# Gate projection in four column groups, a later wait for the samples' sums, and the experts' combine as three bf16 products

## What was changed

The gate projection puts the product of block k into column group k % 4 of bank 6, with its weights widened to 32 columns (zeros beyond the 8 gates), so that four groups are accumulated side by side. ScalarE copies the four partial sums out, and one more product with stack4 adds them up; the products that need the gates come one tile of the input projection later. The weights' tile lies in mixT now, is cleared by GpSimd first, and its DMA waits for that.

An expert's rows are held as three bf16 parts r = 0, 1, 2 (the rounded row, the rounded rest, and what is left of it). ScalarE writes the first part, VectorE the rest and the other two, and a combine is three bf16 products per row half, added up in the bank. The bias rows ahead of the first expert are split by GpSimd in eight steps, and the loop of TensorE waits for them (`ln1_in` 49). VectorE enters its loop after `gates_table` 1, and waits for the samples' rows (`sample_moved` 7) only at the first sample combine.

```diff
--- before.py
+++ after.py
@@ -121,7 +121,8 @@
         mixT = sb("mixT", [P, KD, TOK])
-        wgate = sb("wgate", [P, KD, 2 * HEADS])
+        wgate = mixT[:, :, :].rearrange("p k n -> p (k n)")[:, 0:KD * EXPERTS].rearrange("p (k n) -> p k n", k=KD)
+        gate_parts = mixT[:, :, :].rearrange("p k n -> p (k n)")[:, 512:512 + TOK]
         wpool = sb("wpool", [P, 4, P])
@@ -254,9 +255,11 @@
         mix_flat = mixT[:, :, :].rearrange("p k n -> p (k n)")
-        eout = mix_flat[:, 0:512]
-        hotT = mix_flat[:, 512:512 + 2 * TOK].rearrange("p (b t) -> p b t", b=2)
-        combine_in = mix_flat[:, 0:512 + 2 * TOK]
+        eout = mix_flat[:, 0:768].bitcast(BF16).rearrange("p (r f) -> p r f", r=3)
+        hotT = mix_flat[:, 768:768 + TOK].bitcast(BF16).rearrange("p (b t) -> p b t", b=2)
+        combine_in = mix_flat[:, 0:768 + TOK]
+        first_rows = lnreg[:, D:D + 512]
+        eout_rest = glu[:, :, :].rearrange("p q f -> p (q f)")
         embedded_rows = mix_flat[:, 1088:1088 + D]
@@ -339,7 +342,8 @@
             load_block(0)
-            sp.dma_start(wgate[:, :, :], w_in[0, :, 2560:2568].rearrange("(k p) n -> p k n", p=P))\
+            sp.wait_ge(sem("pool_chain"), 1)
+            sp.dma_start(wgate[:, :, 0:2 * HEADS], w_in[0, :, 2560:2568].rearrange("(k p) n -> p k n", p=P))\
               .then_inc(sem("gate_in"), 16)
@@ -556,13 +560,19 @@
             for k in range(KD):
-                last = pe.matmul(bank[6][0:2 * HEADS, 0:TOK], wgate[:, k, :], xT[:, k, :],
-                                 start=(k == 0), stop=(k == KD - 1))
+                q = k % 4
+                last = pe.matmul(bank[6][32 * q:32 * q + EXPERTS, 0:TOK], wgate[:, k, :], xT[:, k, :],
+                                 start=(k < 4), stop=(k >= 4))
             last.then_inc(sem("gates_ps"), 1)
             project(2)
-
             pe.wait_ge(sem("gates_done"), 1)
             pe.wait_ge(sem("spread_ready"), 1)
+            pe.matmul(bank[6][0:2 * HEADS, 0:TOK], stack4[:, 0:2 * HEADS], gate_parts, start=True, stop=True)\
+              .then_inc(sem("gates_ps"), 1)
+            project(3)
+
+            pe.wait_ge(sem("gates_done"), 2)
+            pe.wait_ge(sem("spread_ready"), 2)
             pe.matmul(bank[5][0:HEADS, 0:SEQ], ident[0:2 * HEADS, HEADS:2 * HEADS], gates[:, 0:SEQ],
@@ -574,7 +584,7 @@
             last.then_inc(sem("hist_ps"), 1)
-            for t in range(3, 6):
+            for t in range(4, 7):
                 project(t)
@@ -590,12 +600,12 @@
                 if i == 0:
-                    pe.wait_ge(sem("gates_done"), 1)
+                    pe.wait_ge(sem("gates_done"), 2)
                 else:
...
                 pe.transpose(bank[6][0:STATES, i * HD:(i + 1) * HD], scol[:, i, :], ident).then_inc(sem("srow_ps"), 1)
-            for t in range(6, 9):
+            for t in range(7, 9):
                 project(t)
@@ -831,16 +841,18 @@
                 if c < 2:
-                    for h in range(2):
-                        half = slice(BLOCK * h, BLOCK * (h + 1))
-                        last = pe.matmul(banks[h][:, :], hotT[half, buffer, c * P:(c + 1) * P], eout[half, :],
-                                         start=True, stop=True)
-                else:
-                    for q in range(4):
+                    for r in range(3):
                         for h in range(2):
                             half = slice(BLOCK * h, BLOCK * (h + 1))
-                            last = pe.matmul(banks[h][32 * q:32 * q + SAMPLES, 0:P], hotT[half, buffer, SEQ:TOK],
-                                             eout[half, q * P:(q + 1) * P], start=True, stop=True)
+                            last = pe.matmul(banks[h][:, :], hotT[half, buffer, c * P:(c + 1) * P], eout[half, r, :],
+                                             start=(r == 0), stop=(r == 2))
+                else:
+                    for r in range(3):
+                        for q in range(4):
+                            for h in range(2):
+                                half = slice(BLOCK * h, BLOCK * (h + 1))
+                                last = pe.matmul(banks[h][32 * q:32 * q + SAMPLES, 0:P], hotT[half, buffer, SEQ:TOK],
+                                                 eout[half, r, q * P:(q + 1) * P], start=(r == 0), stop=(r == 2))
                 last.then_inc(sem("comb_ps"), 1)
@@ -930,7 +942,7 @@
             early_embedding(1, (1,))
-            pe.wait_ge(sem("ln1_in"), 48)
+            pe.wait_ge(sem("ln1_in"), 49)
             pe.wait_ge(sem("passes_ready"), 1)
@@ -1057,18 +1069,19 @@
             dve.wait_ge(sem("cst_in"), 16)
-            more(dve.tensor_copy(before16, cst[:, C_BEFORE:C_BEFORE + P]))
+            step(dve.tensor_copy(before16, cst[:, C_BEFORE:C_BEFORE + P]))
             more(dve.tensor_copy(ones16, ones))
+            step(dve.tensor_reduce(stack4, ident.rearrange("p (q e) -> p e q", q=4), AX.X, ALU.add), "spread_ready")
             more(dve.memset(far_row, FAR))
             more(dve.memset(mask, 0.0))
-            dve.wait_ge(sem("gates_done"), 1)
+            dve.wait_ge(sem("gates_done"), 2)
             step(TT(s_spread.rearrange("g (b h) -> g b h", h=HEADS),
...
             empty_tile(2)
-            dve.wait_ge(sem("gates_ps"), 2)
+            dve.wait_ge(sem("gates_ps"), 3)
             step(dve.tensor_copy(fgate[:, :], bank[5][0:HEADS, 0:SEQ]))
@@ -1169,7 +1182,6 @@
             step(dve.tensor_reduce(scq, qb, AX.X, ALU.add), "scq_ready")
-            step(dve.tensor_reduce(stack4, ident.rearrange("p (q e) -> p e q", q=4), AX.X, ALU.add))
             dve.wait_ge(sem("wr_ready"), 1)
@@ -1403,6 +1415,8 @@
                 dve.wait_ge(sem("comb_ps"), n * 3 + 3)
+                if j == 0:
+                    dve.wait_ge(sem("sample_moved"), 7)
                 accumulate(2, n, (bank[7], bank[4]))
@@ -1423,6 +1437,12 @@
                 dve.wait_ge(sem("comb_read"), n * 3 + 4)
+                dve.wait_ge(sem("out_high"), n + 1)
+                TT(eout_rest, bank[4][:, :], eout[:, 0, :], ALU.subtract).then_inc(sem("out_parts"), 1)
+                dve.wait_ge(sem("out_parts"), n * 2 + 1)
+                dve.tensor_copy(eout[:, 1, :], eout_rest).then_inc(sem("out_parts"), 1)
+                dve.wait_ge(sem("out_parts"), n * 2 + 2)
+                TT(eout[:, 2, :], eout_rest, eout[:, 1, :], ALU.subtract).then_inc(sem("out_done"), 1)
             dve.wait_ge(sem("dve_chain"), counts["dve_chain"])
@@ -1464,7 +1484,7 @@
             npass = dve.value_load(extra[0:1, 0:1], min_val=0, max_val=PASSES - 1) + 1
-            dve.wait_ge(sem("sample_moved"), 7)
+            dve.wait_ge(sem("gates_table"), 1)
             with dve.Fori(0, npass * EXPERTS, STEP) as n:
@@ -1560,6 +1580,8 @@
             act.wait_ge(sem("gates_ps"), 1)
+            act.copy(gate_parts, bank[6][:, 0:TOK]).then_inc(sem("gates_done"), 1)
+            act.wait_ge(sem("gates_ps"), 2)
             act.wait_ge(sem("gate_in"), 48)
@@ -1713,7 +1735,7 @@
             for half in range(2):
-                act.dma_start(eout[BLOCK * half:BLOCK * half + 1, :], ln1_b[0:1, 512 * half:512 * half + 512])\
+                act.dma_start(first_rows[BLOCK * half:BLOCK * half + 1, :], ln1_b[0:1, 512 * half:512 * half + 512])\
                    .then_inc(sem("ln1_in"), 16)
@@ -1737,14 +1759,14 @@
                 act.wait_ge(sem("units_used"), n * UNITS + UNITS)
-                act.copy(eout, bank[4][:, :]).then_inc(sem("out_done"), 1)
+                act.copy(eout[:, 0, :], bank[4][:, :]).then_inc(sem("out_high"), 1)
             act.wait_ge(sem("gathered"), 1)
...
             act.nop().then_inc(sem("out_done"), 1)
-            act.wait_ge(sem("gates_table"), 1)
+            act.wait_ge(sem("gates_table"), 2)
             for q in range(1, 4):
@@ -1828,6 +1850,7 @@
                 pool.wait_ge(sem("pool_chain"), chain[0])
+            step(pool.memset(wgate, 0.0))
             step(pool.memset(window[:, :, 0:16], 0.0))
@@ -1900,6 +1923,15 @@
             step(pool.memset(gate_table[:, :, 0:1], ALPHA))
+            pool.engine_nop().then_inc(sem("gates_table"), 1)
+            pool.wait_ge(sem("ln1_in"), 48)
+            for half in range(2):
+                row = slice(BLOCK * half, BLOCK * half + 1)
+                step(pool.tensor_copy(eout[row, 0, :], first_rows[row, :]))
+                step(pool.tensor_tensor(first_rows[row, :], first_rows[row, :], eout[row, 0, :], ALU.subtract))
+                step(pool.tensor_copy(eout[row, 1, :], first_rows[row, :]))
+                step(pool.tensor_tensor(eout[row, 2, :], first_rows[row, :], eout[row, 1, :], ALU.subtract))
+            pool.engine_nop().then_inc(sem("ln1_in"), 1)
             for i, c in enumerate(ORDER):
```

## What the kernel has to compute

```python
proj = x @ w_in                                   # 1024 -> 2568, the last 8 columns are the gates
u, q, k, v, o, gi, gf = jnp.split(proj, cuts, axis=-1)
ig = gi.astype(F32) + b_i.astype(F32)
lf = jax.nn.log_sigmoid(gf.astype(F32) + b_f.astype(F32))
...
x1 = layer_norm(DN_ALPHA * x + mix, ln1_g, ln1_b)
# moe(x1): for every expert e and each of its tokens
h = xb @ w1[e] + b1[e]
glu = jnp.minimum(h[:, ::2], SWIGLU_LIMIT)
lin = jnp.clip(h[:, 1::2], -SWIGLU_LIMIT, SWIGLU_LIMIT)
a = glu * jax.nn.sigmoid(SWIGLU_ALPHA * glu) * (lin + 1)
out = (a @ w2[e] + b2[e]) * g[:, None]            # added to the token's row
...
x2 = layer_norm(DN_ALPHA * x1 + ff, ln2_g, ln2_b)
y = x2 + jax.nn.sigmoid(x2 @ w_ple_gate) * (p.astype(x2.dtype) @ w_ple)
```

## Where the time went without the edit

| what | value |
|---|---|
| time, median of 3 runs | 1126.58 us (1123.76 to 1128.13) |
| the profiled execution | 1123.24 us, span 1121.4 us |
| PE busy | 1101.8 us (98%) |
| DVE, ACT, POOL busy | 409.7, 165.0, 74.6 us |
| granted TensorE clock | 1.0 throughout |
| DMA | 440.45 MB, mean 393 GB/s |
| chain that ended last | PE 87%, DMA 10%, DVE 1%, issue 1% |

### One profiled run, no edit

One profiled execution on the slowest core, in us unless ns is written; L12 is line 12 of the kernel. 1 busy time (PEld: TensorE's weight loads), 2 busy tenths in 40 slices (PEclk: granted clock), 3 DMA queues, 4 the chain that ended last, 5 costly groups with the idle time before them and its releaser, 6 DMA issues.

```text
span 1121.4 us, 14785 instructions
## 1 busy us (share of the span) xinstructions
PE 1101.8 (98%) x5704; PEld 428.8 (38%) x5704; DVE 409.7 (37%) x875; ACT 165.0 (15%) x309; POOL 74.6 (7%) x101
## 2 busy tenths in 40 slices
PE   7999999999999999999999999999999999999998
PEld 5888433333333333333333333333333333333344
DVE  1657573333333333333333333333333333222255
ACT  1532241001000100010000100010001000100033
POOL 0746510000000000000000000000000000000000
PEclk9999999999999999999999999999999999999999
DMA  9986779999999999999999999999999999999971
GB/s 320 269 352 240 256 280 390 424 429 428 428 428 428 430 428 427 429 428 429 430 428 428 428 428 429 429 428 428 430 428 430 429 427 428 430 427 430 427 285 39
DMA packets 47699, 440.45 MB, mean 393 GB/s; under 512 B 10512, under 2 KB 11788, under 8 KB 22741
## 3 DMA queue, kind: packets, MB, share of 16 engines
q1 hardware_dynamic: 46489, 436.94, 93.9%
q0 software_dynamic: 896, 2.66, 0.7%
q10 hardware_dynamic: 292, 0.56, 0.1%
HBM read 436.61 MB, written 3.77 MB: 393 GB/s over the span
## 4 chain that ended last, share of the span: by engine, by line
PE 87%; DMA 10%; DVE 1%; issue 1%; ACT 0%; POOL 0%; SPq 0%; DVEq 0%; ACTq 0%; POOLq 0%
PE bank L875 35%; PE bank L917 18%; DMA ring<-in_w_mlp 9%; PE bank L814 7%; PE bank L508 6%; PE bank L836 5%; PE bank L993 2%; PE bank L678 2%; PE bank L849 2%; PE bank L899 2%; PE bank L862 1%; DMA ring<-in_w_in 1%; PE bank L906 1%; PE bank L842 1%; PE bank L828 1%
## 5 line engine op out<-in xcount | busy, mean ns | idle before, releaser
L875 PE MATMUL bank<-ring,proj 128*64 128x512 f32 x2048 | 466.1, 597 | 4.4 <-DMA ring<-in_w_mlp 4.4
L1387 DVE SCALAR_TENSOR_TENSOR xT<-bank,proj,xT 128x512 f32<-128x512 f32 x128 | 90.2, 746 | 442.2 <-PE bank L836 437.7
L875 PEld LDWEIGHTS bank<-ring,proj 128*64 128x64 f32 x2048 | 135.6, 136 | 288.0 <-issue 247.3
L917 PE MATMUL bank<-ring,wpool 128*64 128x512 f32 x1024 | 225.2, 593 | 0.0
L917 PEld LDWEIGHTS bank<-ring,wpool 128*64 128x64 f32 x1024 | 71.5, 137 | 129.6 <-issue 128.8
L1732 ACT ACTIVATE proj<-proj 128x256 f32<-128x256 f32 x64 | 26.7, 417 | 547.5 <-DVE proj L1414 547.5
L814 PE MATMUL bank<-xreg,proj 128*64 128x512 f32 (+1 forms) x396 | 95.4, 600 | 0.1
L836 PE MATMUL bank<-mixT 64*128 64x512 f32 x264 | 74.6, 642 | 1.7 <-DVE xT L1387 1.2
L508 PE MATMUL bank<-xT,ring 128*128 128x264 f32 x320 | 73.9, 389 | 1.7 <-DMA ring<-in_w_in 1.7
L508 PEld LDWEIGHTS bank<-xT,ring 128*128 128x128 f32 x320 | 60.2, 190 | 13.2 <-DMA ring<-in_w_in 1.5
L1740 ACT COPY mixT<-bank 128x512 f32<-128x512 f32 x32 | 18.7, 585 | 232.3 <-PE bank L917 232.3
(11 more groups left out here) (335 smaller groups left out, 630.9 us busy)
## 6 DMA issues: line engine op xcount, KB each, us to landing
ring<-in_w_mlp SPq DMA_DIRECT2D x192, 2048.0 KB, 23.4
ring<-in_w_in SPq DMA_DIRECT2D x10, 1024.0 KB, 11.7
ring<-in_w_out SPq DMA_DIRECT2D x4, 1024.0 KB, 8.3
ring<-in_w_ple_gate SPq DMA_DIRECT2D x4, 1024.0 KB, 27.7
xreg<-in_x_prompt SPq DMA_DIRECT2D x4, 512.0 KB, 4.9
ring<-q_row SPq DMA_DIRECT2D x1, 2048.0 KB, 7.1
ring<-k_row SPq DMA_DIRECT2D x1, 2048.0 KB, 8.1
out<-ring POOLq DMA_DIRECT2D x1, 2048.0 KB, 14.4
```

Of the source, the lines that this page charges most:

```text
L875: last = pe.matmul(bank[q][BLOCK * t:BLOCK * (t + 1), :], xgT[:, k % 4, k // 4, :], ring[:, s, col:col + 512], start=False, stop=(k == KD ...
L917: last = pe.matmul(bank[4][BLOCK * h:BLOCK * (h + 1), :], aT[:, m, BLOCK * t:BLOCK * (t + 1)], w[:, k % 2, 512 * h:512 * h + 512], start=F ...
L1387: ins = STT(total[:, c, s], ins_bank[h][:, :], gate_table[:, c, bass.ds(n, 1)], total[:, c, s], ALU.mult, ALU.add)
```

## Forecast, written ahead of the run

The weight stream was taken to bound the expert loop. Loop start +0.8 us, less 1.2 and 0.6 in the first expert, moved the stream's end about -1; the tail added 2 less 0.8. Sum about 0: 1126.4 us, range 1122.5 to 1131.

## Measured

Change in run time: +0.98%.

The changed kernel takes 1135.54 us (1135.02 to 1137.73, 3 runs) against 1126.58 us before. The ratio to the kernel before is 1.0098, with a 95% interval of 1.008 to 1.0115: 9 to 13 us slower. (The two medians, of 3 runs each, lie 9.0 us apart, the lower edge of that.) The forecast was 1126.4 us, with a range to 1131.0.

The account below looks back on a forecast made before the run.

Parts of the forecast that it names:

- The weight stream bounds the loop, so that the cheaper combines bring almost nothing: Expert loop: weights need 29.3 us per expert, TensorE 28.46; about 20 us saved in combines mostly lets TensorE meet the stream earlier.
- VectorE's parts fit between the last down product and the combine: Each expert: VectorE's parts, about 2 us after ScalarE's 0.59 us copy, fit into 3.9 us, so nothing waits.
- The split is ready at 160 us, 0.8 us later than the loop began before: Ahead of the loop: bias rows land, GpSimd's eight steps take about 9 us, ready at 160; +0.8 us against 159.2 before.
- The gates come out 1.7 us cheaper: Gate projection: four column groups take 1.3 us instead of 3.06, with the summing product: -1.7 us.
- The tail grows by 1.2 us (+2 for VectorE's parts, -0.8 by the combines): After the last expert: VectorE's parts lie open, +2 us, less 0.8 us of combines.
- The later wait for the samples' sums removes 1.2 us: First expert: waiting later for the sample sums takes away 1.2 us of TensorE's wait.
- The forecast's other side: Slower case: GpSimd's eight steps take twice the estimate and VectorE's open parts 3 us, about 1135 us; slower by over 0.5%: chance 0.09.
- a maximum of two nearly equal times: Loop start: the loop could have begun at 157.5 us, but waits for GpSimd's split bias rows, ready at 160.

## Afterwards

### Why the prediction was wrong

The change made the kernel slower by about 11 us (ratio 1.0098, 1.008 to 1.0115) because the loop over the experts now waits for GpSimd to split the two bias rows, and the weight stream, which sets the loop's length, can't go on before the loop has used its first weights. The loop's first pair of weights was issued 12.3 us later than before (175.62 against 163.32), and the last one landed 11.7 us later. TensorE stood idle for 6.99 us there, with 0 GB/s on the DMA queues, and came back at the lower clock. With six of GpSimd's eight steps left out (the bias rows rounded to one bf16 part) the kernel took 1127.19 us, ratio 1.0019 (1.0007 to 1.0031): 8.9 of the 11 us.

- **The weight stream bounds the loop, so that the cheaper combines bring almost nothing: right.** The combine fell from 1.06 to 0.75 us and TensorE's expert from 28.46 to 27.77. With the first combine's products issued twice, 20.8 us more for TensorE, the time rose by 1.2 us (ratios 1.0109 and 1.0098), and the last weights landed at 1072.02 instead of 1072.70. In eight kernels the stretch from the first bias product of the loop to the last landing was 900.3 to 903.7 us. The Trainium skill, "DMA: Bandwidth & Descriptors", section "Where 436 GB/s comes from", gives a ceiling of 435.2 GB/s for the SBUF side; the 428 GB/s of the loop lie 2% under it. The same section puts the HBM side at about 358 GB/s and has it bind for transfers from HBM; the weights come from HBM here, at 428, and the measurement decides.
- **VectorE's parts fit between the last down product and the combine: right.** Leaving them out did not shorten that stretch (903.0 against 902.8 us).
- **The split is ready at 160 us, 0.8 us later than the loop began before: wrong, and the step that failed.** The last step ended at 168.68 and the first bias product came at 169.95. Three terms of that sum were too small or missing. The transfer took 5.2 us from its issue to GpSimd's first step in place of 2.7. From the last step to the loop's first product it took 1.3 us, for which there was no term. And the transfer was issued 5.5 us later than the forecast had it (153.73 against 148.2). The steps themselves took 9.7 us against "about 9", near in part by luck: at the 0.60 us of a cast and the 1.14 us of a subtraction the eight would have taken 7.0, and the rest was mostly waiting for VectorE. Of the 5.5 us some 3 were chance of that one execution, but they do not decide it: with the readers of the gates put back one tile earlier the transfer was issued at 148.89, near the forecast, and the first product still came at 165.12, after 7.00 us of idle time. That kernel took 1134.00 us, ratio 1.0075 (1.0054 to 1.0096).
- **The gates come out 1.7 us cheaper: wrong.** The projection did shrink, from 3.65 to 1.04 us (the 3.06 of the forecast were 13 of its 16 records), and the summing product took 0.6, but its readers came one tile later. VectorE, which works in order, then had the gates' chain ahead of the copy of tile 4, and TensorE waited 2.36 us for that copy. The gate part alone, put into the kernel before, took 1126.22 us, ratio 1.0008: no gain. The forecast counted TensorE's products and not the order of VectorE's work.
- **The clock had no term: wrong.** After the 6.99 us of idle time TensorE was granted 0.50 (1.2 GHz), and its first 16 up products took 4.78 us instead of 3.61. The first expert took 29.36 us instead of the 27.80 without the pause: 1.6 us. The stretches of the kernels with the pause are 902.8 to 903.7 us, those with the bf16 combines and no pause 900.3 and 900.4; what the other 1 to 2 us of that difference are was not traced.
- **The tail grows by 1.2 us (+2 for VectorE's parts, -0.8 by the combines): half right.** The parts took 2.0 us. But after that gap the granted clock was down (0.67 from 1090.5 to 1093 us): the last combine took 1.40 us instead of 0.75 and the product group after it 4.38 instead of 3.63. The tail grew from 60.4 to 63.2 us. With VectorE's second and third part left out it was 59.7 us, and the kernel took 1133.80 us, ratio 1.0075 (1.0047 to 1.0103).
- **The later wait for the samples' sums removes 1.2 us: right** by the trace. With one part of the bias rows the loop began at 160.47, nearly as early as before, and the wait of 1.21 us ahead of the first expert's second combine was gone; the first expert took 27.80 us against 29.76. It is in the 900.3 and 900.4 against 901.8 us of stretch.

The forecast's other side named the right place, GpSimd's steps, and the right time, 1135 us, but with half of the right cause: the steps did not take twice the estimate, they began 8 us late. That its time came out is luck. Besides, the loop's start was a maximum of two nearly equal times (157.5 and 160 by the estimate), one of them new and made of four unmeasured terms, and 0.09 was too small a chance for it.

Sum by the ratios: 8.9 us for the bias rows, 2.6 for the parts in the tail, 0.9 for the gates, less some 1.4 us of the stretch by cheaper combines and the wait taken away: 11.0 us. Each of these ratios is uncertain by 1 to 3 us, so that the sum comes out to the tenth is luck; the 8.9 alone is clear of noise. With the first two removed (by leaving the rests out) and the gates' readers put back before tile 3, the kernel took 1121.77 us, ratio 0.9968 (0.9957 to 0.998).

The three falls of the clock and the waits are read from one profiled execution of each kernel, and that of the changed kernel was its slowest (1137.73 us). What stays open: a version that keeps all three parts of the bias rows and splits them before the loop needs them, from an earlier load, was not tried.

### What to carry to other kernels

Where a transfer stream sets a loop, a microsecond before its first freed buffer is a microsecond at the end, and twenty saved or added on the busy engine inside are nearly none. When a change puts a small engine's serial steps before such a loop, work out the time at which they begin, with the transfer's landing and the shifts upstream, and the time from the last step to the first product, as carefully as the steps. And a pause of an engine with a lowered clock costs more than its length: here 6.99 us of idle time were followed by 1.6 us of slower products.

### What the hardware showed that was not expected

- GpSimd and VectorE held each other up, and the one that began second paid. VectorE's product of two SBUF tensors with 1024 elements per partition (L1470) took 1.20 to 1.22 us before; beside GpSimd's eight steps it took 1.63, 1.77 and 2.02. GpSimd's 1x512 subtraction took 1.14 us at its shortest and 2.01 and 1.62 at the start of the split, and one of the casts 1.49 instead of 0.60. In order of time: the subtraction that began at 159.64, while VectorE's product ran until 160.64, took 0.87 us more than its 1.14. The last subtraction began at 167.54, before VectorE's product at 167.75; it kept its 1.14 us and the product took 0.8 us more. With GpSimd's steps cut to two casts, VectorE's product (begun at 156.41) kept its 1.22 us and the two casts (from 156.67) took 2.08 together. Operations of VectorE that read PSUM stayed as they were (L1389, 0.69 us). The Trainium skill, "SBUF — State Buffer", section "Who interferes with whom", says that a VectorE instruction with two SBUF inputs contends with a GpSimd instruction that reads SBUF, through the shared read interface; the trace agrees, 0.4 to 0.9 us longer for the one held up.
- Steps of GpSimd on a single partition are not cheap: 0.60 us for a 1x512 cast and 1.14 for a subtraction, where 128 partitions of 256 elements took 0.61 for a two-input operation. By these two the time goes with the elements of a partition (512 against 256), and 128 partitions cost no more than one.
- The granted clock fell after short waits, and not every time: after 2.36 us of idle time the next 16 records took 5.51 us in one run and 3.83 in another, and after 0.87 us a group of 64 took 16.17 in one and 14.49 in another. Each of these falls cost 1.7 us. The 3.83 us do not always mean that it stayed up: in the changed kernel the clock came down some microseconds later (0.69 from 45 to 50 us). The times of one kernel spread with it: of 19 runs of the kernel before, those with a mean clock of 1.0 took 1123.27 to 1124.52 us and those with 0.997 or 0.998 took 1125.07 to 1127.34.
